# A convolution's shifted copies in four transfers a chunk instead of sixteen, with pooling products and the last convolution in other places

**Profiler page.** The page is one execution under the profiler, slowest core; times in us unless marked ns, Lnnn a source line. Parts: engine busy times, 40 slices in busy tenths (PEclk is TensorE's granted clock), DMA queues, the critical chain, the costliest instruction groups (busy, mean ns, idle before and its releaser), DMA issues.

```text
span 1388.0 us, 23962 instructions; the slowest of 8 cores (1380.0 to 1388.0 us)
## 1 busy us (share of the span) xinstructions
PE 1307.4 (94%) x8791; PEld 640.5 (46%) x8946; DVE 548.9 (40%) x1017; ACT 317.4 (23%) x592; POOL 118.9 (9%) x211
## 2 busy tenths in 40 slices
PE   4969899999999999999999999999999999999992
PEld 1434344444444444444444444444444444444441
DVE  3673565634441242233134224323412422331488
ACT  4605564554432100200110110020011002002232
POOL 1221111100000000000000000000000000000000
PEclk9989999999999999999999999999999999999996
DMA  8978567677439444444444444444444444444115
GB/s 193 226 160 157 96 117 146 128 221 145 77 59 171 72 67 76 76 65 73 76 71 68 76 73 67 75 76 68 71 76 73 67 75 77 66 73 76 31 48 211
DMA packets 43392, 135.99 MB, mean 98 GB/s; under 512 B 8288, under 2 KB 10464, under 8 KB 42720
## 3 DMA queue, kind: packets, MB, share of 16 engines
q0 software_dynamic: 25488, 89.73, 40.0%
q1 hardware_dynamic: 17792, 44.73, 11.0%
HBM read 201.37 MB, written 12.11 MB: 154 GB/s over the span
## 4 chain that ended last, share of the span: by engine, by line
PE 86%; issue 3%; SPq 3%; DMA 3%; DVE 2%; ACT 1%; POOL 0%; DVEq 0%; ACTq 0%; POOLq 0%
PE psum L532 34%; PE psum L543 33%; PE psum L503 9%; PE psum L401 6%; SPq L282 3%; PE psum L458 2%; DMA arena<-arena 2%; PE psum L435 1%; DMA arena<-xs 1%; DVE arena L734 0%; DVE arena L938 0%; POOL arena L341 0%; PE psum L482 0%; DVE arena L818 0%; PE psum L408 0%
## 5 line engine op out<-in xcount | busy, mean ns | idle before, releaser
L543 PE MATMUL psum<-arena 128*128 128x512 bf16 (+1 forms) x3011 | 471.1, 316 | 5.2 <-DVE arena L900 1.4
L532 PE MATMUL psum<-arena 128*128 128x512 bf16 (+1 forms) x3015 | 470.4, 316 | 3.0
L543 PEld LDWEIGHTS psum<-arena 128*128 128x128 bf16 x3072 | 231.2, 98 | 245.1 <-issue 3.5
L900 DVE TENSOR_TENSOR arena<-psum,arena 128x512 f32<-128x512 f32 (+1 forms) x432 | 220.4, 533 | 313.2 <-PE psum L543 257.2
L532 PEld LDWEIGHTS psum<-arena 128*128 128x128 bf16 x3072 | 230.9, 98 | 242.3 <-issue 1.1
L711 ACT ACTIVATE arena<-arena 128x512 bf16<-128x512 f32 (+1 forms) x192 | 90.0, 499 | 792.1 <-DVE arena L926 792.1
L926 DVE SCALAR_TENSOR_TENSOR arena<-psum,arena 128x512 f32<-128x512 f32 (+1 forms) x192 | 97.2, 533 | 372.8 <-PE psum L532 367.5
L401 PE MATMUL psum<-arena 128*128 128x512 bf16 (+1 forms) x1043 | 166.6, 319 | 3.5 <-DVE arena L775 2.1
L401 PEld LDWEIGHTS psum<-arena 128*128 128x128 bf16 x1056 | 83.6, 98 | 85.8 <-issue 8.8
L503 PE MATMUL psum<-arena 128*128 128x512 bf16 (+1 forms) x754 | 120.3, 320 | 1.1 <-ACT arena L679 0.4
L503 PEld LDWEIGHTS psum<-arena 128*128 128x128 bf16 x768 | 58.3, 99 | 63.2 <-issue 4.4
(11 more groups left out here) (56 smaller groups left out, 385.5 us busy)
## 6 DMA issues: line engine op xcount, KB each, us to landing
arena<-w_up POOLq DMA_DIRECT2D x64, 512.0 KB, 5.2
arena<-w_down POOLq DMA_DIRECT2D x64, 512.0 KB, 5.2
arena<-arena SPq DMA_DIRECT2D x128, 100.0 KB, 3.5
arena<-w_in POOLq DMA_DIRECT2D x24, 512.0 KB, 9.5
arena<-xr SPq DMA_DIRECT2D x4, 2176.0 KB, 12.1
arena<-xs SPq DMA_DIRECT2D x16, 512.0 KB, 11.8
arena<-w_out POOLq DMA_DIRECT2D x16, 512.0 KB, 6.4
y<-arena SPq DMA_DIRECT2D x16, 512.0 KB, 3.1
```

The lines of the kernel that those rows point to most:

```text
L532: ins = eng.matmul(bank(b, n), W16[slot][:, c, :], H2T[:, c, c0:c0 + n], start=(c == 0), stop=(c == 15))
L543: ins = eng.matmul(bank(b, n), lhs, AT[:, f, c0:c0 + n], start=(f == 0), stop=(f == 7))
L900: eng.tensor_tensor(out=X1[d][:, c0:c0 + n], in0=bank(b, n), in1=X1[d][:, c0:c0 + n], op=ALU.add).then_inc(s_read["dve"], 1)
```

**Starting point.**

- time, median of 3: 1386.6 us (1386.1 to 1519.04)
- profiled execution's own time: 1389.08 us
- its span, slowest core (of 1380.0 to 1388.0 us): 1388.0 us
- TensorE busy: 1307.4 us, 94%
- VectorE / ScalarE / GpSimd busy: 548.9 / 317.4 / 118.9 us
- chain that ended last, by engine: PE 86%, issue 3%, SP queue 3%, DMA 3%, VectorE 2%, ScalarE 1%
- DMA issues arena<-arena on the SP queue (the shifted copies): 128 of 100.0 KB, 3.5 us to landing (median)

**Computes.**

```python
def mixer(h, conv_hist, pool_hist, pos0, w_in, w_dw, b_dw, ln_g, ln_b, w_pool, pool_scale, w_out):
    proj = jnp.einsum('btd,de->bte', h, w_in)
    a = proj[..., :C_CONV]
    gate = proj[..., C_CONV:2 * C_CONV]
    xb = proj[..., 2 * C_CONV:]
    u = a * jax.nn.sigmoid(gate)
    u_full = jnp.concatenate([conv_hist.astype(u.dtype), u], axis=1)
    c = depthwise_causal_conv(u_full, w_dw, b_dw)          # 31 taps, one filter per channel
    c = jax.nn.silu(head_layernorm(c, ln_g, ln_b))         # heads of 128 channels
    p = multiscale_pool(pool_hist.astype(xb.dtype), xb, pos0, w_pool, pool_scale)  # windows 2, 4, 8, 16
    y = jnp.einsum('bte,ed->btd', jnp.concatenate([c, p], axis=-1), w_out)
    ...

# the layer
xp = xp + mixer(rmsnorm(xp, norm_mix_g), ...)
xp = xp + sq_relu_mlp(rmsnorm(xp, norm_ffn_g), w_up, w_down)
```

**Change tried.** The four shifts of 32 channels go in one transfer that writes 128 partitions, channel by channel (partition 4c+s in place of 32s+c); the tap weights and the identity that spreads them are permuted on the host to match, and the semaphore thresholds are divided by four. Pooling product 3 moves behind layer norm 2, product 2 behind convolution 4; convolution 7, product 1 and layer norm 7 move ahead of projection x0; product 0 is issued between two blocks of the output projection. The first two output chunks leave out three terms at first (7, 8 and 9) where it was one (7). The first quarter of the residual is loaded in four transfers with semaphores of their own.

```diff
@@ -38,10 +38,10 @@
 TBK = [(0, 512), (512, 512), (1024, 64)]
 
 FIRST = [("g", 0), ("a", 0), ("g", 1), ("a", 1), ("g", 2)]
-MAIN = [("x", 7), ("x", 6), ("cv", 0), ("g", 3), ("ln", 0), ("a", 3), ("cv", 1), ("x", 5), ("ln", 1), ("pm", 3), ("g", 4),
-        ("cv", 2), ("a", 4), ("ln", 2), ("x", 4), ("cv", 3), ("g", 5), ("ln", 3), ("pm", 2), ("a", 5), ("cv", 4), ("g", 6),
+MAIN = [("x", 7), ("x", 6), ("cv", 0), ("g", 3), ("ln", 0), ("a", 3), ("cv", 1), ("x", 5), ("ln", 1), ("g", 4),
+        ("cv", 2), ("a", 4), ("ln", 2), ("pm", 3), ("x", 4), ("cv", 3), ("g", 5), ("ln", 3), ("a", 5), ("cv", 4), ("pm", 2), ("g", 6),
         ("ln", 4), ("a", 6), ("cv", 5), ("x", 3), ("ln", 5), ("g", 7), ("cv", 6), ("a", 7), ("ln", 6), ("x", 2), ("x", 1),
-        ("x", 0), ("cv", 7), ("pm", 1), ("pm", 0), ("ln", 7)]
+        ("cv", 7), ("pm", 1), ("ln", 7), ("x", 0), ("pm", 0)]
 CHUNKS = FIRST + [("a", 2)] + [it for it in MAIN if it[0] in "gax"]
 
 MIXED = [("a", 2, 0), ("g", 0, 2), ("a", 2, 1), ("a", 0, 2), ("g", 1, 2), ("a", 1, 2), ("g", 2, 2), ("a", 2, 2)]
@@ -236,7 +236,7 @@
         s_gv, s_par, s_wp = sem("gv_in"), sem("par_in"), sem("wp_in")
         s_hist = [sem("hist_in%d" % i) for i in range(3)]
         s_xh = [sem("xhist_in%d" % i) for i in range(2)]
-        s_xr = [sem("xr_in%d" % i) for i in range(4)]
+        s_xr = [sem("xr_in%d" % i) for i in range(7)]
         s_r = sem("r_in")
         s_const = sem("const_ready")
         s_sq, s_acc = sem("square"), sem("sum_step")
@@ -277,10 +277,9 @@
                 eng.wait_ge(s_u, j + 1)
                 if j >= 1:
                     eng.wait_ge(s_unit, done(("cv", j - 1, 2)))
+
                 for q in range(4):
-                    for s in range(4):
-                        eng.dma_start(out=R[q][32 * s:32 * s + 32, :],
-                                      in_=U[j % 3][32 * q:32 * q + 32, 2 * s:2 * s + RW]).then_inc(s_r, 16)
+                    eng.dma_start(out=R[q], in_=bc(U[j % 3][32 * q:32 * q + 32, :], [[2, 4], [1, RW]])).then_inc(s_r, 16)
 
             load_xhist(0)
             load_xhist(1)
@@ -292,13 +291,14 @@
                     load_xhist(7 - j + 1)
 
             eng.wait_ge(s_pool, 8)
-            eng.dma_start(out=X1Q[0], in_=xr_d[0]).then_inc(s_xr[0], 16)
+            for d in range(4):
+                eng.dma_start(out=X1[d], in_=xr_d[0, :, NTOK * d:NTOK * d + NTOK]).then_inc(s_xr[d], 16)
             eng.wait_ge(s_unit, done(("pm", 0, 1, 2)))
-            eng.wait_ge(s_r, 256 * 8)
-            eng.dma_start(out=X1Q[1], in_=xr_d[1]).then_inc(s_xr[1], 16)
+            eng.wait_ge(s_r, 64 * 8)
+            eng.dma_start(out=X1Q[1], in_=xr_d[1]).then_inc(s_xr[4], 16)
             eng.wait_ge(s_ct, 8)
-            eng.dma_start(out=X1Q[2], in_=xr_d[2]).then_inc(s_xr[2], 16)
-            eng.dma_start(out=X1Q[3], in_=xr_d[3]).then_inc(s_xr[3], 16)
+            eng.dma_start(out=X1Q[2], in_=xr_d[2]).then_inc(s_xr[5], 16)
+            eng.dma_start(out=X1Q[3], in_=xr_d[3]).then_inc(s_xr[6], 16)
             eng.wait_ge(s_unit, done(("wo", 15, 2)))
             eng.dma_start(out=uo_d, in_=UFP.rearrange("p j t -> p (j t)")).then_inc(s_out, 16)
             eng.dma_start(out=xo_d, in_=XFP.rearrange("p j t -> p (j t)")).then_inc(s_out, 16)
@@ -332,7 +332,7 @@
 
             def load_hist(j):
                 if j >= 3:
-                    eng.wait_ge(s_r, 256 * (j - 2))
+                    eng.wait_ge(s_r, 64 * (j - 2))
                 eng.dma_start(out=U[j % 3][:, PC:PC + NSEQ * 34], in_=uch_d[j]).then_inc(s_hist[j % 3], 16)
 
             def sig_times_rs(j, tb):
@@ -443,7 +443,7 @@
 
             def conv(j):
                 eng.wait_ge(s_wt, j + 1)
-                eng.wait_ge(s_r, 256 * (j + 1))
+                eng.wait_ge(s_r, 64 * (j + 1))
                 for tb, (c0, n) in enumerate(TBK):
                     b = begin(("cv", j, tb))
                     for k in range(8):
@@ -482,6 +482,18 @@
                             ins = eng.matmul(out, WP[:, gi, kc, oc * 128:(oc + 1) * 128], rhs, start=(kc == 0), stop=(kc == 1))
                         ins.then_inc(s_unit, 1)
 
+            def out_part(d, tb, slot, chunks, first, last):
+                c0, n = TBK[tb]
+                b = begin(("wo", d, tb)) if first else units[("wo", d, tb)] % 8
+                for c in chunks:
+                    ins = eng.matmul(bank(b, n), W16[slot][:, c, :], HC[:, c, c0:c0 + n], start=(first and c == chunks[0]),
+                                     stop=(last and c == chunks[-1]))
+                if last:
+                    ins.then_inc(s_unit, 1)
+
+
+            most = [0, 1, 2, 3, 4, 5, 6] + list(range(10, 16))
+
             n = 6
             for kind, j in MAIN:
                 if kind in "gax":
@@ -493,30 +505,23 @@
                     conv(j)
                 if kind == "ln":
                     layer_norm(j)
-                if kind == "pm":
+                if kind == "pm" and j > 0:
                     pool_mm(j)
 
-            def out_part(d, tb, slot, chunks, first, last):
-                c0, n = TBK[tb]
-                b = begin(("wo", d, tb)) if first else units[("wo", d, tb)] % 8
-                for c in chunks:
-                    ins = eng.matmul(bank(b, n), W16[slot][:, c, :], HC[:, c, c0:c0 + n], start=(first and c == chunks[0]),
-                                     stop=(last and c == chunks[-1]))
-                if last:
-                    ins.then_inc(s_unit, 1)
-
-
             eng.wait_ge(s_ct, 7)
+            eng.wait_ge(s_read["act"], RANK[("pm", 1, 1, 2)])
+            for tb in range(2):
+                out_part(0, tb, weights(BLK_WO), most, True, False)
+            pool_mm(0)
+            out_part(0, 2, BLK_WO % NR, most, True, False)
+            for tb in range(3):
+                out_part(1, tb, weights(BLK_WO + 1), most, True, False)
+
+            eng.wait_ge(s_ct, 8)
             eng.wait_ge(s_read["act"], RANK[("pm", 0, 1, 2)])
-            most = [0, 1, 2, 3, 4, 5, 6] + list(range(8, 16))
-            for d in range(2):
-                slot = weights(BLK_WO + d)
-                for tb in range(3):
-                    out_part(d, tb, slot, most, True, False)
-            eng.wait_ge(s_ct, 8)
             for d in range(2):
                 for tb in range(3):
-                    out_part(d, tb, (BLK_WO + d) % NR, [7], False, True)
+                    out_part(d, tb, (BLK_WO + d) % NR, [7, 8, 9], False, True)
             for d, tb in WO_ORDER[6:]:
                 out_part(d, tb, weights(BLK_WO + d) if tb == 0 else (BLK_WO + d) % NR, list(range(16)), True, True)
 
@@ -678,7 +683,6 @@
                             jo = 2 * j + oc
                             eng.activation(out=HC[:, 8 + jo, c0:c0 + n], in_=bank(b, n), func=AF.Identity, scale=PRM[:, jo, 3:4]
                                            ).then_inc(s_read["act"], 1)
-            silu_gate(7)
             tables(LOGEXP)
 
             def square(k, d, tb):
@@ -891,9 +895,6 @@
                     due = j
                     if j + 2 < 8:
                         taps(j + 2)
-            normalise(7)
-            silu(7)
-
             def mix_add(name, d, tb):
                 c0, n = TBK[tb]
                 b = got(name)
@@ -907,7 +908,7 @@
                     add_square(ACC[:, c0:c0 + n], RR[i % 3][:, 0:n], i)
 
             for n, (d, tb) in enumerate(WO_ORDER):
-                eng.wait_ge(s_xr[d // 4], 16)
+                eng.wait_ge(s_xr[d if d < 4 else 3 + d // 4], 16)
                 mix_add(("wo", d, tb), d, tb)
                 if n >= 1:
                     take_square(1, *WO_ORDER[n - 1])
@@ -974,8 +975,8 @@
 
     tap = np.zeros((32, CC), np.float32)
     tap[0:31] = f(w_dw)[0]
-    tap = f(tap.reshape(4, 4, 2, 8, 4, 32).transpose(1, 5, 3, 4, 0, 2).reshape(128, 256))
-    i32 = f(np.tile(np.eye(32, dtype=np.float32), (4, 1)))
+    tap = f(tap.reshape(4, 4, 2, 8, 4, 32).transpose(5, 1, 3, 4, 0, 2).reshape(128, 256))
+    i32 = f(np.repeat(np.eye(32, dtype=np.float32), 4, axis=0))
     cols = lambda w, cb: w.reshape(16, 128, w.shape[1] // cb, cb).transpose(2, 1, 0, 3).reshape(w.shape[1] // cb, 128, 16 * cb)
     win = cols(f(w_in)[0], 128)
     win = f(win[[ROW[kind] // 128 + j for kind, j in CHUNKS]])
```

**Outcome.** Run time went down by 1.2%.

The changed kernel took 1370.61 us (median of 4, 1369.59 to 1371.48) against 1386.6 us before: a ratio of 0.9884, 95% interval 0.9864 to 0.9903, which is some 16 us. The spans of its eight cores are 1365.0 to 1369.3 us.

What follows compares the result with a forecast made beforehand. TensorE, busy 94% of the span, was taken to set the time. Gains of 9 + 3 + 5 + 3 = 20 us, less about 1 for new bank waits, gave 1386.6 - 19 = 1368 us, between 1359 and 1378.

Steps and rivals of the forecast that it cites:

- less 1: Deduction from the summed gains: new bank waits would cost about 1 us.
- The limit of the prize: TensorE's idle and slow-clock time between 80 and 320 us: about 31 us, 2.3%, is all the change could gain.
- The moved product: Pooling product that waits 6.6 us for VectorE comes one convolution later: nearly all of 7.9 + 2.9, say 9 us.
- the slow clock behind it: Stretch 120-160 us: 2.9 us to be had if TensorE's busy time shrinks with the granted clock, 0.91.
- The copies: Four issues for sixteen: 3.2 us from two smaller waits and 5 us at the first convolution.
- two short waits: TensorE's two smaller waits for copies would be removed: 12.8 - 9.6 = 3.2 us.
- half of the first convolution's: Its 9.6 us wait for copies may shorten only by half, DMA engines being 93% busy; with the clock, 5 us.
- A set of copies: A chunk's copies, 17.5 us from first issue to last landing, should take 8 to 10 with four issues.
- The end of the mixer: Reordering there replaces 2.0 + 3.1 us by smaller waits: a gain of 3 us.
- smaller waits: At the mixer's end, expected since the last pooling is asked for sooner after its projection.
- the strongest way to a slower kernel: Output projection stalls, clock falls, copies give nothing: about 1390 us; chance of slower 0.02.

**Why the prediction was right, and where its terms were not.**

**The whole.** The forecast was 1368 us, between 1359 and 1378, most likely within 2%; 1370.6 us was measured, 1.2% less than before. Two things make the 16 us, and runs with each put back or done alone size them: the copies in four issues (about 9 us by themselves: 1379.3 us, beside 1388.5 before on that chip) and the moved pooling products (1378.9 us with them back; the ratio to the kernel before went from 0.9884 to 0.993, so 0.46% or 6.4 us). The new end of the mixer adds about 0.5 us at most that can be seen (0.9888 without it). 9 + 6.4 + 0.5 is the 16 us that was measured; it has to be, since these are steps on one way from the kernel before to the changed one. Each ratio is known to about 0.2%, some 3 us, so the split is rough. The mean span of the eight cores scatters less (standard deviation 0.2 to 1.0 us). By it the copies give 7.1 us, the products 8.7 or 7.1 and the end 0.2 or 1.8, according to which of these two is added first: 16.0 in all, beside the 8, 9 and 3, less 1, that were forecast. No term is out by more than 3 us, and the one that may be nothing is the end.

**The limit of the prize** was right. It was read as idle time of TensorE plus busy time at a reduced clock in the stretches that the change touches, 31 us; that ruled out most of a gain over 2%. Summed up over the cores, the traces account for the result: the waits for copies fell from a mean of 10.5 to 5.0 us, those of the pooling products for VectorE from 7.9 to 0.4 us, 13 us together; on the slowest cores TensorE's busy time fell by another 4.1 us (1307.4 to 1303.3) for the same matmuls, as the granted clock rose from 0.984 to 0.989.

**The moved product** was put at 9 us: nearly all of its waits for VectorE's pooling, 7.9 us, and of 2.9 us of slow clock. It is worth 6.4 by the slowest core's time, uncertain by some 3, and 7.1 or 8.7 by the mean of the cores, so the 9 was somewhat high. The wait was read rightly: 6.6 us in one piece, which came back whole with the products at their old places and left only 0.6 us elsewhere when they moved. The mis-sized term is the slow clock behind it, which is real but was booked too high: the projection behind the wait took 8.1 to 9.7 us on the eight cores where 7.7 is usual, so 0.4 to 2 us longer and not 2.9. From 120 to 165 us the granted clock was 0.89 to 0.92 on every core with the product at its old place, new copies or old, and 0.94 to 1.00 with the whole change; where it stayed below 1.00, on two cores, the second convolution had waited 3.0 and 3.9 us for copies.

**The copies** were put at 8 us, 3 for two short waits and 5 for half of the first convolution's. They measured 9 by themselves (7.1 on the mean of the cores) and 5 on top of the new order (0.992 to 0.9884; 6.5 on the mean). That half of the first convolution's wait would stay since the DMA engines are busy was right: on the mean of the cores the longest wait for copies went from 8.9 to 4.4 us. A set of copies was expected to need 8 to 10 us; the first two need 18 to 19, and one in a quieter stretch, from 171.5 us, up to 11.6. With the six weight loads of that time held back they landed in 11 us and both convolutions ran without a wait, so what is left there is traffic of others on the same engines. Holding the loads did not help the kernel (1377.1 us), because a history load that stands behind them on GpSimd's queue went out 16.6 us later and landed late, and TensorE waited 12.1 us for what hung on it; the cost lies mostly in the order of that queue, since the load's own way took 24.0 us instead of 18.5. The Trainium skill, page "DMA: Bandwidth & Descriptors", section "Issuing engines are not separate DMA queues", says that transfers issued by different engines run on the same 16 DMA engines and interleave; these runs agree, 11 against 18 us.

**What in the copies brings it** is the number of issues, as the prediction took it. Sixteen issues in the new layout, with 32 rows on both sides of each, took 1377.2 us, the same as sixteen old ones in the new order (1377.7 us; the intervals, 0.9908 to 0.9934 and 0.990 to 0.9941, overlap). An issue of the sixteen takes about 0.59 us on its queue, one after another, and the last one's landing comes behind them. The first set shows it, on the slowest core before and then after:

```profile
78.09 11.74 SPq L282 DMA_DIRECT2D arena<-arena  x16
```

```profile
77.85 6.46 SPq L282 DMA_DIRECT2D arena<-arena  x4
```

Its issuing fell from 11.7 to 6.5 us, while from the end of issuing to the last landing it took 12.4 us before and 11.9 after: what the first convolution gained, 9.6 to 3.8 us of waiting, is the time of issuing.

**The end of the mixer** was put at 3 us and is worth 0.5 (0.2 to 1.8 on the mean of the cores). The step that failed is that the new order would have smaller waits: on the slowest cores TensorE idles 2.06 us where it idled 1.97. Layer norm 7 waits for banks that ScalarE still has to empty, as it did. What the new end changes is the clock behind the wait: over 255-305 us it was 0.93 to 0.97 on four cores of eight before and 1.00 on all after; with only the old end put back it was 0.97 on four cores, 1.5 us of 50. That the new end lifts the clock is not shown beyond this. The stall of the output projection that the prediction named as the strongest way to a slower kernel did not come: its one new wait is 0.7 us.

**Whether the parts overlap** is not settled. By the slowest core's time the new order without the new copies gave 11 us, with them 7 (0.9934 to 0.9884), and what each part gives alone, 11 + 9, adds up to 20 us and not 16; but each of these is uncertain by some 3 us, and by the mean of the cores 9.5 + 7.1 = 16.6 stands beside 16.0, which is hardly any overlap. A small one is seen on core 0, where the fourth convolution waited 3.4 us before and then ran 1.6 us longer; that wait went with either part alone: shorter copies remove it, and a product moved between two convolutions gives long copies the time.

**What to carry to other kernels.**

Add up the idle and slow-clock time of the limiting engine in the stretches that a change touches: it bounds the gain before any part is judged. A wait for a transfer has three parts that are cured in different ways, the queue's issues, the engines' own time and the traffic of others; count issues first, and when a transfer is cut or merged look at the rows of both sides. When two parts of a change each give a just-in-time wait more room, test each with and without the other before adding them, and compare the mean of the cores beside the slowest one, whose scatter here was as large as the overlap in question. Before a load is held back, see what stands behind it on the same queue.

**What the runs showed of the hardware that was not expected.**

Cutting a copy of 32 source rows and 128 destination rows into four of 8 and 32 cost some 74 us over the uncut one (1446.5 us; ratios 1.0416 and 0.9884), at about half the DMA engines' busy share (0.48 against 0.94) and half their GB/s (93 against 198); cutting it into four of 32 and 32 rows cost about 5 us (1377.2 us, 0.9921), with packets that took the same time in total (10.5% of 1377 us, and 10.0% of 1445 us for the slow cut). Rewriting a copy into more pieces of equal size is thus not neutral: with the same bytes and the same number of issues, the rows on the two sides made the difference between these cuts. That they act through the number of engines is argued from the busy share and the packets, not seen.
